# Weights laid out by slabs on the host: an encoder layer on eight cores

**Profiler page.** How to read it: one execution, slowest core, us unless ns; L and a number is a source line. 1 busy time by engine, 2 the same in 40 slices (tenths; PEclk the granted TensorE clock), 3 DMA queues, 4 the chain that set the end, 5 groups by cost and what they waited for, 6 DMA issues and landing times.

```text
span 3237.8 us, 33567 instructions; the slowest of 8 cores (3218.2 to 3237.8 us)
## 1 busy us (share of the span) xinstructions
PE 2577.4 (80%) x11832; PEld 1114.0 (34%) x11832; DVE 1052.9 (33%) x1306; ACT 1079.9 (33%) x1575; POOL 311.0 (10%) x365
## 2 busy tenths in 40 slices
PE   1979797979788887479769779869679769678878
PEld 1434343434333443223224323324223334222333
DVE  2141414232333324331431431532431532422432
ACT  1121212122221212259121359221369222378221
POOL 1202010111101020000011000011000011000110
PEclk7989898989898998789889889989889989889989
DMA  9949494958778695710469410569310579310684
GB/s 181 141 96 135 90 135 97 136 99 110 99 98 107 94 115 99 118 23 7 72 91 140 91 30 7 83 89 138 78 30 11 84 94 135 59 30 10 103 100 71
DMA packets 376209, 285.46 MB, mean 88 GB/s; under 512 B 7920, under 2 KB 354160, under 8 KB 376048
## 3 DMA queue, kind: packets, MB, share of 16 engines
q0 software_dynamic: 357552, 227.69, 54.4%
q1 hardware_dynamic: 18496, 55.62, 5.3%
HBM read 489.98 MB, written 16.78 MB: 157 GB/s over the span
## 4 chain that ended last, share of the span: by engine, by line
PE 54%; DMA 13%; DVE 11%; ACT 11%; issue 9%; another core or an unknown queue 2%; POOL 1%; ACTq 0%; DVEq 0%; SPq 0%; POOLq 0%
PE pa L806 23%; PE pb L818 14%; ACT mx L549 7%; DMA wun<-wu 6%; DMA wun<-w_pr 3%; PE pa L907 2%; DVE hT L598 2%; PE pb L961 2%; PE pa L961 2%; PE pa L792 2%; DVE sg L736 1%; DVE mx L622 1%; PE pa L858 1%; PE pb L929 1%
## 5 line engine op out<-in xcount | busy, mean ns | idle before, releaser
L806 PE MATMUL pa<-hT,wun 128*128 128x512 bf16 x4224 | 945.7, 386 | 68.0 <-DMA wun<-wu 43.7
L806 PEld LDWEIGHTS pa<-hT,wun 128*128 128x128 bf16 x4224 | 415.5, 99 | 595.4 <-issue 125.4
L818 PE MATMUL pb<-wd,AT 128*128 128x512 bf16 x2112 | 461.3, 379 | 20.9 <-DVE AT L606 20.9
L606 DVE TENSOR_TENSOR AT<-sg,pa 128x512 bf16<-128x512 f32 x264 | 181.6, 688 | 833.8 <-ACT sg L476 833.8
L476 ACT ACTIVATE sg<-pa 128x512 f32<-128x512 f32 x264 | 157.7, 597 | 728.2 <-PE pa L806 728.1
L549 ACT ACTIVATE mx<-pa 128x1024 bf16<-128x1024 f32 x352 | 367.6, 1174 | 19.9 <-PE pa L921 19.7
L818 PEld LDWEIGHTS pb<-wd,AT 128*128 128x128 bf16 x2112 | 204.9, 98 | 267.6 <-issue 26.5
L410 POOL DMA_DIRECT2D wun<-wg x132 | 116.5, 883 | 1305.6 <-PE pa L806 764.7
L792 PE MATMUL pa<-ident,htok 128*128 128x128 bf16 x784 | 77.7, 259 | 198.3 <-DVE htok L592 140.0
L929 PE MATMUL pb<-mx,VA 128*128 128x512 bf16 x512 | 195.8, 382 | 21.9 <-ACT mx L549 21.9
L931 PE MATMUL pb<-mx,VB 128*128 128x512 bf16 x512 | 196.1, 383 | 0.0
(11 more groups left out here) (123 smaller groups left out, 2255.1 us busy)
## 6 DMA issues: line engine op xcount, KB each, us to landing
wun<-wg POOLq DMA_DIRECT2D x132, 512.0 KB, 9.7
wun<-wu POOLq DMA_DIRECT2D x132, 512.0 KB, 11.9
wun<-w_bg POOLq DMA_DIRECT2D x24, 1024.0 KB, 9.3
xr<-xin SPq DMA_DIRECT2D x32, 512.0 KB, 3.5
wun<-w_pr POOLq DMA_DIRECT2D x24, 512.0 KB, 10.8
wd<-wd POOLq DMA_DIRECT2D x4, 2816.0 KB, 50.4
wun<-w_kkv POOLq DMA_DIRECT2D x8, 1024.0 KB, 13.2
x1s<-xr SPq DMA_DIRECT2D x16, 512.0 KB, 2.7
```

The lines of the kernel that those rows point to most:

```text
L606: e.tensor_tensor(out=AT[:, j, :], in0=sg[j % 2][:, :], in1=p[:, 1, :], op=ALU.mult).then_inc(s["at"], T.up("at", t, j))
L806: i = e.matmul(p[:, a, :], lhsT=weights(key, 8)[:, k, c * 128:(c + 1) * 128], rhs=hT[:, k, :], start=(k == 0), stop=(k == 7))
L818: i = e.matmul(p[:, a, :], lhsT=AT[:, j, b * 128:(b + 1) * 128], rhs=wd[:, j, a * 512:(a + 1) * 512], start=(j == 0), stop=(j == NJ - 1))
```

**Starting point.**

| what | value |
|---|---|
| time, median of 3 runs | 3247.97 us (3241.34 to 3257.19) |
| time of the profiled execution | 3239.33 us |
| its span, slowest core (core 6) | 3237.8 us; all cores 3218.2 to 3237.8 us |
| mean granted TensorE clock | 0.906 to 0.908 of full speed |
| TensorE (PE) busy | 2577.4 us, 80% of the span |
| VectorE (DVE), ScalarE (ACT), GpSimd (POOL) busy | 33%, 33%, 10% |
| GpSimd's load queue (q0) | 357552 packets, 227.69 MB, 54.4% of the 16 DMA engines' span |
| SyncE's queue (q1) | 18496 packets, 55.62 MB, 5.3% |
| chain that ended last, by engine | PE 54%, DMA 13%, DVE 11%, ACT 11%, issue 9% |

**Reference program.**

```python
h = rmsnorm(x, ffn1_pre)
x = x + 0.5 * rmsnorm(swiglu(h, ffn1_w_gate, ffn1_w_up, ffn1_w_down), ffn1_post)

h = rmsnorm(x, mix_pre)
q, k, v, gu, gv, qm = split(h @ w_in)
br_attn = gqa(rope(rmsnorm(q)), rope(rmsnorm(k)), v) @ w_proj_attn
br_gmlp = spatial_gate(gelu(gu), gelu(gv), w_s, b_s) @ w_proj_gmlp
br_mem  = cross_attention(qm, rmsnorm(mem) @ w_mem_kv) @ w_proj_mem
gates = sigmoid(h @ w_branch_gate + b_branch_gate)      # three gates for each channel
merged = gates[0] * br_attn + gates[1] * br_gmlp + gates[2] * br_mem
x = x + rmsnorm(merged @ w_out, mix_post)

h = rmsnorm(x, ffn2_pre)
x = x + 0.5 * rmsnorm(swiglu(h, ffn2_w_gate, ffn2_w_up, ffn2_w_down), ffn2_post)
# swiglu(h, g, u, d) = (silu(h @ g) * (h @ u)) @ d
```

**Modification.** Every weight is declared as a list of slabs. A slab holds for each of the 128 partitions all that one load brings it, one after another: 8 blocks of rows x 256 columns for the FFN's gate and up, 8 x 512 for the mixers' weights, 4 x 512 for the projections, 11 x 1024 for half of the down matrix. The host puts the arrays into this order. The load on the device is then a plain 128-row copy, with the same destination, the same bytes, the same order and the same waits as before.

```diff
-    wg = [din("wg1", [D, DFF]), din("wg2", [D, DFF])]
+    wg = [din("wg1", [NJ // 2, 128, 2048]), din("wg2", [NJ // 2, 128, 2048])]
...
-    wdn = [din("wd1", [DFF, D]), din("wd2", [DFF, D])]
-    w_kkv = din("w_kkv", [D, 512])
+    wdn = [din("wd1", [2, 128, 11 * D]), din("wd2", [2, 128, 11 * D])]
+    w_kkv = din("w_kkv", [1, 128, 4096])
...
-    w_pr = din("w_pr", [512, 3072])
+    w_pr = din("w_pr", [6, 128, 2048])
...
-    def kview(w):
-        return w.rearrange("(k p) n -> p k n", p=128)
...
-            def load(key, src, k):
+            def load(key, src):
                 for ev in unit_before[key]:
                     e.wait_ge(s[ev[0]], T.at(*ev))
                 sem = unit_sem(key)
-                e.dma_start(out=weights(key, k), in_=src).then_inc(s[sem], T.up(sem, key, by=16))
+                u, n = place[key]
+                e.dma_start(out=wun[:, u:u + n, :].rearrange("p a n -> p (a n)"), in_=src
+                            ).then_inc(s[sem], T.up(sem, key, by=16))
 
             def load_wd(which):
-                v = wdn[which].rearrange("(j p) n -> p j n", p=128)
                 for h in range(2):
-                    e.dma_start(out=wd[:, h * 11:(h + 1) * 11, :], in_=v[:, h * 11:(h + 1) * 11, :]
+                    e.dma_start(out=wd[:, h * 11:(h + 1) * 11, :].rearrange("p j n -> p (j n)"), in_=wdn[which][h]
                                 ).then_inc(s[f"wd{h}"], T.up(f"wd{h}", which, by=16))
 
             def load_ffn(t, which):
                 for jj in range(NJ // 2):
-                    load(("wg", t, jj), kview(wg[which])[:, :, jj * 256:(jj + 1) * 256], 8)
-                    load(("wu", t, jj), kview(wu[which])[:, :, jj * 256:(jj + 1) * 256], 8)
+                    load(("wg", t, jj), wg[which][jj])
+                    load(("wu", t, jj), wu[which][jj])
...
+def _slabs(w, n):
+
+    k, cols = w.shape
+    return np.ascontiguousarray(w.reshape(k // 128, 128, cols // n, n).transpose(2, 1, 0, 3).reshape(cols // n, 128, -1))
...
+    wd_rows = lambda w: w.reshape(2, 11, 128, D).transpose(0, 2, 1, 3).reshape(2, 128, 11 * D)
```

More of the change, by code:

```diff
@@ L213, in build_pass @@
     rope = din("rope", [2, 128, SEQ])
-    wg = [din("wg1", [D, DFF]), din("wg2", [D, DFF])]
-    wu = [din("wu1", [D, DFF]), din("wu2", [D, DFF])]
-    wdn = [din("wd1", [DFF, D]), din("wd2", [DFF, D])]
-    w_kkv = din("w_kkv", [D, 512])
[L218 to L222, removed]
-    w_pr = din("w_pr", [512, 3072])
-    w_out = din("w_out", [D, D])
-    w_mkv = din("w_mkv", [D, D])
+    wg = [din("wg1", [NJ // 2, 128, 2048]), din("wg2", [NJ // 2, 128, 2048])]
+    wu = [din("wu1", [NJ // 2, 128, 2048]), din("wu2", [NJ // 2, 128, 2048])]
+    wdn = [din("wd1", [2, 128, 11 * D]), din("wd2", [2, 128, 11 * D])]
+    w_kkv = din("w_kkv", [1, 128, 4096])
+    w_q = din("w_q", [2, 128, 4096])
+    w_gu = din("w_gu", [1, 128, 4096])
+    w_gv = din("w_gv", [1, 128, 4096])
+    w_qm = din("w_qm", [1, 128, 4096])
+    w_bg = din("w_bg", [6, 128, 4096])
+    w_pr = din("w_pr", [6, 128, 2048])
+    w_out = din("w_out", [2, 128, 4096])
+    w_mkv = din("w_mkv", [2, 128, 4096])
     cols_d = din("cols", [128, 64])
@@ L419, in load_ffn @@
                 for jj in range(NJ // 2):
-                    load(("wg", t, jj), kview(wg[which])[:, :, jj * 256:(jj + 1) * 256], 8)
-                    load(("wu", t, jj), kview(wu[which])[:, :, jj * 256:(jj + 1) * 256], 8)
+                    load(("wg", t, jj), wg[which][jj])
+                    load(("wu", t, jj), wu[which][jj])
             for i in range(2):
-                load(("mkv", i), kview(w_mkv)[:, :, i * 512:(i + 1) * 512], 8)
+                load(("mkv", i), w_mkv[i])
             load_wd(0)
@@ L427, in pool @@
                 load_ffn(t, 0)
-                load(("kkv", t), kview(w_kkv), 8)
+                load(("kkv", t), w_kkv[0])
             e.wait_ge(s["dn"], T.at("dn", NA - 1, 3))
@@ L431, in pool @@
             for tb in range(NB):
-                load(("gv", tb), kview(w_gv), 8)
-                load(("qm", tb), kview(w_qm), 8)
-                load(("gm", tb), kview(w_gu), 8)
+                load(("gv", tb), w_gv[0])
+                load(("qm", tb), w_qm[0])
+                load(("gm", tb), w_gu[0])
                 for i in range(2):
-                    load(("q", tb, i), kview(w_q)[:, :, i * 512:(i + 1) * 512], 8)
+                    load(("q", tb, i), w_q[i])
                 for g in range(6):
-                    load(("bg", tb, g), kview(w_bg)[:, :, g * 512:(g + 1) * 512], 8)
-                    load(("pr", tb, g), kview(w_pr)[:, :, g * 512:(g + 1) * 512], 4)
+                    load(("bg", tb, g), w_bg[g])
+                    load(("pr", tb, g), w_pr[g])
                 for i in range(2):
-                    load(("wo", tb, i), kview(w_out)[:, :, i * 512:(i + 1) * 512], 8)
+                    load(("wo", tb, i), w_out[i])
                 load_ffn(NA + tb, 1)
@@ L1081 @@
     cos_t, sin_t = _rope_tables()
+    wd_rows = lambda w: w.reshape(2, 11, 128, D).transpose(0, 2, 1, 3).reshape(2, 128, 11 * D)
     shared = dict(
-        wg1=f("ffn1_w_gate")[0], wu1=f("ffn1_w_up")[0], wd1=f("ffn1_w_down")[0],
-        wg2=f("ffn2_w_gate")[0], wu2=f("ffn2_w_up")[0], wd2=f("ffn2_w_down")[0],
-        w_kkv=w_kkv, w_q=w_q, w_gu=w_gu, w_gv=w_gv, w_qm=w_qm, w_bg=w_bg, w_pr=w_pr,
-        w_out=f("w_out")[0], w_mkv=f("w_mem_kv")[0], cols=cols, rows=rows, wsT=wsT)
+        wg1=_slabs(f("ffn1_w_gate")[0], 256), wu1=_slabs(f("ffn1_w_up")[0], 256), wd1=wd_rows(f("ffn1_w_down")[0]),
+        wg2=_slabs(f("ffn2_w_gate")[0], 256), wu2=_slabs(f("ffn2_w_up")[0], 256), wd2=wd_rows(f("ffn2_w_down")[0]),
+        w_kkv=_slabs(w_kkv, 512), w_q=_slabs(w_q, 512), w_gu=_slabs(w_gu, 512), w_gv=_slabs(w_gv, 512),
+        w_qm=_slabs(w_qm, 512), w_bg=_slabs(w_bg, 512), w_pr=_slabs(w_pr, 512),
+        w_out=_slabs(f("w_out")[0], 512), w_mkv=_slabs(f("w_mem_kv")[0], 512), cols=cols, rows=rows, wsT=wsT)
     shared = {k: np.ascontiguousarray(v) for k, v in shared.items()}
```

**Predicted.** TensorE was taken to bound the kernel most of the time. Terms of -11, -19, -8 and -9 us made -47, less a few us returning, so -43: 3205 us, with 3160 to 3244 holding it 8 times in 10.

**Outcome.** The edit saved 0.65% of the run time.

The changed kernel took 3225.16 us (median) against 3247.97 us before: ratio 0.9935, 95% interval 0.992 to 0.9949, so 0.65% faster where 1.3% was forecast. The profiled executions, from which the rows come, took 3239.33 us before and 3225.16 us after.

What follows compares the result with a forecast made beforehand.

Steps and rivals of the forecast that it cites:

- output weights: At the merge: loads can't be issued before it frees their units, so the 40.2 us wait falls by a fifth, -8 us.
- waits for VectorE: Waits that loads had hidid would come back: a few us, taking the sum from -47 to -43 us.
- TensorE's waits for loads: Where TensorE waits for a weight load, in five places: up to 150.8 us, the most the change can win directly.
- Short waits for up slabs: In the FFN: 21 short waits for up slabs, 13.5 us, nearly go, -11 us.
- Loads at the start and at the second down matrix: Waits of 30.2, 16.1 and 24.3 us give only some -9 us, as most bytes already come in 4 KB pieces.
- Projections: At the mixers' projections: the 26.5 us of waits for their weights mostly go, -19 us.
- faster by a fifth of the engines' time for a byte: All weight loads: larger pieces take a fifth less DMA time a byte, from 0.132 ns against 0.106 ns.
- The way to slower: FFN steps: long pieces written less evenly by the 16 engines, adding some 160 us, 3408 us; slower by over 0.5%: 0.12.

**Why the prediction was right in its direction and nearly twice too large.**

The forecast was 43 us less, the timed medians show 22.8 us, the profiled executions 14.2 us. The main cause of the outcome: the FFN's gate and up loads, whose pieces grew from 1 KB to 8 KB, landed sooner and took TensorE's short waits in the FFN away, and 11 us of what that won were given back at the second load of the down matrix, whose long packets held up other loads. On one chip the kernel before took 3238.1 us, the changed kernel 3221.9 us, and the changed kernel with only the down matrix back in rows 3209.5 us; 11.1 us of the last 12.4 lie between the eighth and the ninth tile (541.9 and 530.8 us). The forecast failed in two terms: the waits for the mixers' projections and output weights, which were to give 27 us and gave 6, and the second load of the down matrix, which was to gain a few us and cost 7. Behind the second stands a step put far too small: 4 us of waits were to come back as waits for VectorE, and 71 us did.

- The forecast named TensorE's waits for loads, 151 us, as all that could be won. It let 47 us of them go and had 4 us come back as waits for VectorE. In means over the eight cores waits for loads fell by 83 us (149.7 to 66.6), and waits for VectorE grew by 71 us (403.9 to 474.6), while the profiled span fell by 14 us: VectorE in its turn waited for other loads. At the start alone, 32 us less of waiting for the first up slabs and 10 us less for the memory's weights stand against 37 us more of waiting for VectorE.
- Short waits for up slabs, forecast -11 us: right. The seven tiles of the first FFN took 1050.1 us instead of 1059.1 us (-9.0 us). With gate and up alone in slabs they took 1050.1 us too, on another chip, so this term is theirs.
- Loads at the start and at the second down matrix, forecast -9 us together. This step had the wrong sign for its second half. The start gave -6.8 us, the second down matrix cost +7.0 us. The forecast looked at the weights' queue alone: most of these bytes already came in pieces of 4 KB, so little would change. But GpSimd's and SyncE's loads share 16 engines (the profile counts 54.4% and 5.3% of the same 16). A packet of the down matrix grew from 2,048 written bytes and 0.17 us to 22,528 bytes and 2.1 us, and in that stretch SyncE's loads of rotary tables and gains took 51 and 54 us instead of 21. TensorE first used the mixers' first weights, gv, 24 us after they had landed (issued at 1248.4 us, landed in 47.3 us, used at 1319.4 us). Cutting the very same slab into 11 transfers brought tables and gains back to 20 and 21 us and the kernel to within 2 us of the one with rows: it is the packet's length, not the place in memory. At the first load of the down matrix the same delay cost nothing: the tokens landed after 59 us in the changed kernel and after 29 us with the down matrix in rows, but on the same chip the first tile's down product came at 157.7 us in both, since without that delay TensorE waited 33 us for the first up slab.
- The Trainium skill, "DMA: Bandwidth & Descriptors", section "Queues, rings and completion order", says that each engine takes turns between its queues packet by packet. The landings of 51 us with long and 20 us with short packets of the same bytes agree with it.
- Projections, forecast -19 us, and output weights, -8 us. These are the mis-sized terms: means over the eight cores went from 27.1 to 22.0 us and from 39.6 to 38.6 us. The forecast took loads to be faster by a fifth of the engines' time for a byte, read where packets grew from 590 to 1534 bytes, and applied it to loads whose packets already wrote 1 KB. Engine time for a byte did fall by a fifth there too (0.096 ns at 1 KB, 0.076 at 8 KB, medians of the packet records), but the loads did not land sooner (the branch gates' weights, bg, 9.3 to 9.2 us, the projections 10.8 to 11.1 us). Engine time is not the rate: at 0.096 ns a byte 16 engines one packet at a time would write 167 GB/s, and bursts before the change reached 208, so packets' times overlap, as the 110.4% of 16 engines in the forecast's FFN stretch says too. In the merge, where the three branches are projected and added, the top of a burst rose by 6%, not by a fifth. Written GB/s between 1555 and 1640 us, 40 equal slices, before:

```profile
GB/s 0 0 0 0 4 0 0 0 122 200 207 208 207 43 12 0 0 45 197 208 189 102 58 192 207 201 82 8 2 116 208 193 167 61 142 206 139 0 0 4
```

and after:

```profile
GB/s 0 4 0 0 0 39 175 156 143 170 191 125 0 0 0 120 173 210 204 71 135 139 193 206 29 8 58 200 220 197 66 127 216 143 8 0 0 150 204 197
```

- The way to slower, long pieces written less evenly by the engines, did not come: gate and up land 2.2 to 2.6 us sooner. Long packets did harm in another way, to the other queue.
- Piece by piece the profiled executions give -6.8 us at the start, -9.0 us in the first FFN, +7.0 us at the second down matrix and -6.1 us in the last three tiles, -14.9 us in all. The timed medians differ by 22.8 us; the profiled execution of the kernel before was 8.6 us quicker than its median, and its runs varied by 16 us.

What stays open: with gate and up alone in slabs the kernel took 3226.7 us, with all but the down matrix in slabs 3215.4 us on the same chip. About 10 of these 11 us lie in the last three tiles, about 5 are shorter waits for the projections, the rest is not explained. The start took 160.8 us with gate and up alone in slabs, 159.8 us with all but the down matrix, and 164.9 us (cores 4 to 7) with the down matrix alone on that chip, so most of its gain seems to come from gate and up; the kernel before was not profiled there. And with the down matrix alone in slabs the kernel took 3273.2 us against 3270.0 us before: the loss of 7 us is not clear there, and tables and gains landed after some 40 us, not 50, for a reason that was not tried.

**What to carry to other kernels.**

Lay a streamed weight out so that a partition's piece is a few KB long, where pieces are 1 KB or less and the stretch is tight: here the 1 KB pieces gave 43.3 us of 54.6 on one chip, and the weights that already came in 2 KB pieces the other 11.3. Before lengthening the pieces of a bulk load, look at what other queues must land in the same stretch and who waits for it: a load that is not urgent had better go in packets no longer than the urgent ones beside it. Here loads in packets of 2 to 4 KB landed after 20 to 23 us beside a down matrix in 2 KB packets and after 39 to 54 us beside one in 22 KB packets; lengths between were not tried for it. And a removed wait is worth only the time to the next one, so follow the chain one releaser further on.

**What the runs showed of the hardware.**

- Median packet times by bytes written on the load queue: 512 bytes 60 ns, 1 KB 98 ns, 2 KB 173 ns, 4 KB 324 ns, 8 KB 625 ns, 22 KB 2102 ns. For a byte that is 0.117, 0.096, 0.085, 0.079, 0.076 and 0.093 ns. The longest are not the cheapest at the median, but the quickest tenth of them took 1679 ns or less, 0.075 ns a byte: what else is under way counts with the length.
- A load issued in one piece for each partition became one packet for each partition here, of up to 22,528 written bytes.
- GpSimd's time to issue a gate slab fell from 0.87 to 0.53 us (medians).
- The two chips of the experiments differed in how much short pieces cost. The kernel before took 3270.0 us on one chip and 3238.1 us on another, while the kernel with only the down matrix in rows took 3215.4 and 3209.5 us on the same two. The seven tiles of the first FFN took 1059.1 us with 1 KB pieces in the first comparison and 1077.1 us on the first of these two chips (cores 4 to 7, with the down matrix alone in slabs), and about 1050 us with 8 KB pieces wherever they were profiled.
